# Two transformer layers on one core: seven changes to the order of work

**Profiler page.** One profiled execution on the slowest core, in us unless ns is written; L12 is line 12 of the kernel. 1 busy time (PEld: TensorE's weight loads), 2 busy tenths in 40 slices (PEclk: granted clock), 3 DMA queues, 4 the chain that ended last, 5 costly groups with the idle time before them and its releaser, 6 DMA issues.

```text
span 1099.8 us, 19294 instructions
## 1 busy us (share of the span) xinstructions
PE 1071.0 (97%) x8028; PEld 949.2 (86%) x8028; DVE 739.8 (67%) x908; ACT 512.1 (47%) x598; POOL 187.4 (17%) x153
## 2 busy tenths in 40 slices
PE   7999999999999999999999999999999999999997
PEld 7978878989899999888888888889877898888875
DVE  6868554668678788547767644678864677665465
ACT  5484323534565555446343334544753544343353
POOL 1001170000011121001333300150400022422000
PEclk9999999999999999999999999999999999999999
DMA  8543333435464555555656555644433565555551
GB/s 283 186 139 130 99 97 117 152 116 203 163 202 154 191 191 177 194 165 191 191 188 188 188 194 177 234 148 159 154 115 100 170 214 188 184 190 190 191 191 39
DMA packets 125446, 185.38 MB, mean 169 GB/s; under 512 B 3200, under 2 KB 96944, under 8 KB 125376
## 3 DMA queue, kind: packets, MB, share of 16 engines
q1 hardware_dynamic: 123264, 177.60, 49.3%
q0 software_dynamic: 1968, 6.65, 1.9%
q10 hardware_dynamic: 144, 0.13, 0.0%
HBM read 183.31 MB, written 1.05 MB: 168 GB/s over the span
## 4 chain that ended last, share of the span: by engine, by line
PE 62%; DVE 6%; ACT 1%; issue 1%; POOL 0%; POOLq 0%; DVEq 0%; ACTq 0%
PE bank L637 21%; PE bank L624 20%; PE bank L597 10%; PE bank L689 4%; DVE w_lo L1781 2%; PE bank L767 2%; DVE xbc_f L2394 1%; PE bank L1326 1%; PE bank L728 1%; PE bank L1285 1%; DVE x_both L1861 1%; PE bank L1261 1%; DVE y_lo L1828 0%; PE bank L1203 0%; PE bank L1183 0%
## 5 line engine op out<-in xcount | busy, mean ns | idle before, releaser
L1781 DVE TENSOR_TENSOR w_lo<-w_raw,w_hi 128x2048 fp32r<-128x2048 f32 x167 | 398.1, 2392 | 186.6 <-ACT w_hi L1355 186.5
L1355 ACT ACTIVATE w_hi<-w_raw 128x2048 fp32r<-128x2048 f32 x166 | 316.3, 1915 | 144.4 <-DMA w_raw<-in_ffn_w_down 87.3
L597 PE MATMUL bank<-x_both,w_hi 128*128 128x256 f32 x1280 | 232.5, 284 | 2.8 <-DVE w_lo L1781 2.8
L624 PE MATMUL bank<-x_both,w_hi 128*128 128x512 f32 x640 | 218.5, 394 | 0.0
L597 PEld LDWEIGHTS bank<-x_both,w_hi 128*128 128x128 f32 x1280 | 198.1, 190 | 4.3 <-DVE w_lo L1781 2.4
L597 PE MATMUL bank<-x_both,w_lo 128*128 128x256 f32 x640 | 181.0, 283 | 0.0
L624 PE MATMUL bank<-x_both,w_lo 128*128 128x256 f32 x640 | 166.1, 280 | 0.0
L624 PEld LDWEIGHTS bank<-x_both,w_hi 128*128 128x128 f32 x640 | 114.8, 188 | 20.7
L637 PE MATMUL bank<-w_hi,x_both 128*128 128x512 f32 x384 | 127.1, 402 | 0.0
L624 PEld LDWEIGHTS bank<-x_both,w_lo 128*128 128x128 f32 x640 | 120.5, 188 | 6.9
L597 PEld LDWEIGHTS bank<-x_both,w_lo 128*128 128x128 f32 x640 | 121.7, 190 | 0.0
(11 more groups left out here) (456 smaller groups left out, 1546.9 us busy)
## 6 DMA issues: line engine op xcount, KB each, us to landing
w_raw<-in_w_in SPq DMA_DIRECT2D x45, 1024.0 KB, 5.1
w_raw<-in_ffn_w_up SPq DMA_DIRECT2D x44, 1024.0 KB, 5.0
w_raw<-in_ffn_w_down SPq DMA_DIRECT2D x33, 1024.0 KB, 4.9
w_raw<-in_ffn_w_gate SPq DMA_DIRECT2D x22, 1024.0 KB, 5.1
w_raw<-in_w_out SPq DMA_DIRECT2D x12, 1024.0 KB, 5.0
w_raw<-in_w_branch_ret SPq DMA_DIRECT2D x4, 1024.0 KB, 5.1
w_raw<-in_ple_w_gate SPq DMA_DIRECT2D x4, 1024.0 KB, 4.8
w_raw<-in_w_branch_rw SPq DMA_DIRECT2D x2, 1024.0 KB, 4.9
```

The source lines that it names most:

```text
L597: mm = pe.matmul(dst, w[:, w_slot, c0:c0 + P], x, start=(first and n == 0), stop=(last and n == 2))
L624: mm = pe.matmul(dst, w, x, start=(k == 0 and n == 0), stop=(k == KD - 1 and n == 1))
L1355: act.activation(w_hi[:, u % RING, :], w_raw[:, u % RING, :], ACT.Copy).then_inc(hi_split, 1)
L1781: dve.tensor_tensor(w_lo[:, u % RING, :], w_raw[:, u % RING, :], w_hi[:, u % RING, :], ALU.subtract).then_inc(lo_split, 1)
```

**Starting point.**

| what | value |
|---|---|
| median of 3 runs | 1102.37 us (1101.13 to 1103.44) |
| the profiled execution | 1101.56 us, span 1099.8 us |
| TensorE matmul busy | 1071.0 us (97%) |
| TensorE weight load busy | 949.2 us (86%), beside the matmuls |
| VectorE busy | 739.8 us (67%) |
| ScalarE busy | 512.1 us (47%) |
| GpSimd busy | 187.4 us (17%) |
| mean granted TensorE clock | 0.994 of full speed |
| HBM over the span | 168 GB/s |

**Reference program.**

```python
# first layer: two mixers side by side, then a feed-forward with a short convolution
p = rms_norm(h) @ w_in
merged = sigmoid(g_rw) * (rwkv7_mixer(p_rw) @ w_branch_rw) + sigmoid(g_ret) * (retention_mixer(p_ret) @ w_branch_ret)
h = h + rms_norm(merged @ w_out)
h = h + rms_norm(conv_ffn(rms_norm(h), w_up, conv_w, conv_b, w_down))
# second layer
h = h + 0.5 * swiglu(rmsnorm(h), w_gate, w_up, w_down)
u, v, z, xbc, dt = split(rmsnorm(h) @ w_in)
ya = rmsnorm(chunked_spatial_gating(gelu(u), gelu(v)))
yb = mamba2_mixer(z, xbc, dt)                 # state space; scores = (C @ B) * decay, then scores @ x
h = h + concat(ya, yb) @ w_out
h = h + 0.5 * swiglu(rmsnorm(h), ...)
h = h + sigmoid(rmsnorm(h) @ ple_w_gate + b) * (p @ ple_w_proj)
out = rmsnorm(h)
```

**Modification.** Seven places get another order; the products stay the same, apart from the `keep_busy` work in `v`, which goes.

- State-space scores: VectorE multiplies the scores of group n+1 before it adds the result of group n.
- 64-record groups apart: a quarter unit (`f5`) stands between two groups of small matmuls in the last step of the first mixer's triangular solve.
- Convolution's early splits: ScalarE and VectorE split the fourth and fifth unit of `conv_up` ahead of the turned rows and first taps.
- Gate's second unit: pieces 0 and 1 of the last product use their second unit before the wait for the second token half.
- Retention outputs grouped: the second chunk's products with 128 rows come first, those with 64 rows after them.
- `v` by halves: its first block goes into banks 0 and 1, high products first, low ones after; the split of its second unit moves, on ScalarE ahead of the high parts of the activations, on VectorE behind the low parts.
- Weave: the numbers of quarter units in `WEAVE`, and one quarter of `WEAVE_2` behind the last transposes (`f2`).

```diff
--- before.py
+++ after.py
@@ -73,10 +73,10 @@
 
 
 WEAVE = {
-    "pm": 4, "low_rank": 4, "norms": 8, "keys": 5, "l": 4, "t0": 3, "t1": 1, "x1": 2, "t2": 1, "x2": 3,
-    "t3": 1, "x3": 2, "t4": 2, "x4": 2, "t5": 2, "x5": 2, "xa": 1, "xmv": 2, "s0": 2, "u1": 0, "s1": 4,
-    "u2": 1, "s2": 1, "u3": 1, "y": 4, "y2": 3, "yt": 3, "qk": 5, "sc0": 2, "o0": 3, "o1": 3, "stats": 6,
-    "rest0": 0, "rest1": 1,
+    "pm": 5, "low_rank": 4, "norms": 7, "keys": 5, "l": 4, "t0": 3, "t1": 1, "x1": 2, "t2": 1, "x2": 3,
+    "t3": 1, "x3": 2, "t4": 2, "x4": 2, "f5": 1, "t5": 1, "x5": 2, "xa": 1, "xmv": 2, "s0": 2, "u1": 1, "s1": 3,
+    "u2": 1, "s2": 1, "u3": 2, "y": 3, "y2": 3, "yt": 3, "qk": 4, "sc0": 2, "o0": 3, "o1": 3, "stats": 6,
+    "rest0": 0, "rest1": 2,
 }
 BEFORE = {}
 _n = 0
@@ -86,7 +86,7 @@
 assert _n == 4 * (12 + 8 + 2), _n
 
 
-WEAVE_2 = {"xs": 5, "bm": 5, "st": 6, "row": 3, "a0": 2, "a1": 2, "a2": 2, "a3": 0, "f0": 4, "f1": 3}
+WEAVE_2 = {"xs": 5, "bm": 5, "st": 6, "row": 3, "a0": 2, "a1": 2, "a2": 2, "a3": 0, "f0": 4, "f1": 2, "f2": 1}
 BEFORE_2 = {}
 _n = 0
 for _step in WEAVE_2:
@@ -951,6 +951,7 @@
                 elif j == 4:
                     mm = in_blocks(2, block(gm), token(v_rm))
                 else:
+                    fill("f5")
                     mm = against(2, b_f, pm[:, 0:4, :])
                 mm.then_inc(S("rw_f"), 1)
                 fill(f"t{j}")
@@ -1061,11 +1062,12 @@
                     pe.wait_ge(S("ret_qd"), 1)
                 for h in range(8):
                     q, t = h % 2, h // 2
-                    dst = pb[2 * m + q][:, t * P:(t + 1) * P]
-                    mm = pe.matmul(dst, sco[:, q, t, :], vr_rm[:, m, h * P:(h + 1) * P], start=True, stop=not m)
-                    if m:
-                        mm = pe.matmul(dst, qd_f[64 * q:64 * q + 64, t, :], rstate[64 * q:64 * q + 64, t, :],
-                                       start=False, stop=True)
+                    mm = pe.matmul(pb[2 * m + q][:, t * P:(t + 1) * P], sco[:, q, t, :], vr_rm[:, m, h * P:(h + 1) * P],
+                                   start=(t == 0), stop=(not m and t == 3))
+                for h in range(8 * m):
+                    q, t = h % 2, h // 2
+                    mm = pe.matmul(pb[2 * m + q][:, t * P:(t + 1) * P], qd_f[64 * q:64 * q + 64, t, :],
+                                   rstate[64 * q:64 * q + 64, t, :], start=False, stop=(t == 3))
                 mm.then_inc(S("ret_o"), 1)
                 if m == 0:
                     scores(1)
@@ -1159,22 +1161,43 @@
                     unit_r(FIRST[name] + j, None, 4, 4 * (j % 2), 8, x_hi, x_lo, ((4 + 2 * b,), (5 + 2 * b,)))
 
             u = FIRST["v"]
+
+            def v_product(i, m, k, x, w, start=False, stop=False):
+                return pe.matmul(pb[m][:, :], x[:, 4 * i + k, m * P:(m + 1) * P], w[:, (u + i) % RING, k * 512:(k + 1) * 512],
+                                 start=start, stop=stop)
+
+            def v_high(m):
+                for i in range(2):
+                    if not m:
+                        pe.wait_ge(hi_split, u + i + 1)
+                    for k in range(4):
+                        pe.wait_ge(S("norm_hi"), LO_BASE[3] + 8 * m + 4 * i + k + 1)
+                        v_product(i, m, k, x_hi, w_hi, start=(i == 0 and k == 0))
+                        if i == 0:
+                            v_product(i, m, k, x_hi, w_lo)
+
+            def v_low(m, i):
+                for k in range(4):
+                    pe.wait_ge(S("norm_lo"), LO_BASE[3] + 8 * m + 4 * i + k + 1)
+                    mm = v_product(i, m, k, x_lo, w_hi)
+                return mm
+
             pe.wait_ge(lo_split, u + 1)
-            keep_busy(2, 0)
-            pe.wait_ge(S("norm_lo"), LO_BASE[3] + 4)
-            unit_half(u, 4, 0, 0, (4,))
-            keep_busy(2, 0)
+            v_high(0)
+            v_low(0, 0)
             turn_half(3, 1)
-            keep_busy(4, 0)
+            v_low(0, 1)
+            v_high(1)
+            v_low(1, 0).then_inc(unit_used, 1)
+            v_low(1, 1)
             pe.wait_ge(lo_split, u + 2)
-            pe.wait_ge(S("norm_lo"), LO_BASE[3] + 8)
-            unit_half(u + 1, 4, 4, 0, (4,))
-            pe.wait_ge(S("norm_lo"), LO_BASE[3] + 12)
-            unit_half(u, 4, 0, 1, (5,))
-            pe.wait_ge(S("norm_lo"), LO_BASE[3] + 16)
-            unit_half(u + 1, 4, 4, 1, (5,))
+            for m in range(NHALF):
+                for k in range(4):
+                    mm = v_product(1, m, k, x_hi, w_lo, stop=(k == 3))
+            mm.then_inc(unit_used, 1)
             block("v", 1, 0)
             pe.wait_ge(S("dt_wlo"), AGAIN["dt_wlo"][1] + 1)
+            pe.wait_ge(S("uvz_free"), 1)
             for m in range(NHALF):
                 for k in range(KD):
                     both = (pb[0][:, 32 * m:32 * m + 32], x_hi, w_dt_both[:, k, :, :].rearrange("p h n -> p (h n)"))
@@ -1289,6 +1312,7 @@
             fill_2("f1")
             pe.wait_ge(S("ssm_yn"), 4)
             turn_normed(y_rm, "ssm_ytr")
+            fill_2("f2")
             out_rows("mix2_out", 16, y2_hi, y2_lo, first=4, ready=lambda j: pe.wait_ge(S("ssm_lo"), 2 * j - 6))
             up_both("ffn2", 4)
 
@@ -1331,11 +1355,14 @@
             pe.wait_ge(S("norm_lo"), LO_BASE[5] + 8)
             gate_piece(0, (0,))
             gate_piece(1, (0,))
+            pe.wait_ge(lo_split, u + 2)
+            gate_piece(0, (1,))
+            gate_piece(1, (1,))
             pe.wait_ge(S("norm_lo"), LO_BASE[5] + 16)
-            gate_piece(2, (0,))
-            gate_piece(3, (0,))
+            gate_piece(2, (0, 1))
+            gate_piece(3, (0, 1))
             for i in range(4):
-                for j in range(1, 4):
+                for j in range(2, 4):
                     if i == 0:
                         pe.wait_ge(lo_split, u + j + 1)
                     mm = gate_piece(i, (j,))
@@ -1426,11 +1453,14 @@
 
                 squares(n, 0, 0)
                 squares(n, 0, 1)
+                if n == 3:
+                    then()
                 half_hi(n, name, 0, range(4))
                 squares(n, 1, 0)
                 half_hi(n, name, 0, range(4, 8))
                 squares(n, 1, 1)
-                then()
+                if n != 3:
+                    then()
                 half_hi(n, name, 1)
 
             def out_squares(n, m):
@@ -1477,10 +1507,10 @@
             act.wait_ge(S("ret_trig"), 2)
             act.activation(trig[:, 4:6, :, :], trig[:, 2:4, :, :], ACT.Sin).then_inc(S("ret_sin"), 1)
 
-            def block_copy(b, used, dst, func):
+            def block_copy(b, used, dst, func, first_bank=4):
 
                 for m in range(NHALF):
-                    ins = act.activation(dst[:, m, :], pb[4 + 2 * (b % 2) + m][:, :], func)
+                    ins = act.activation(dst[:, m, :], pb[first_bank + 2 * (b % 2) + m][:, :], func)
                 ins.then_inc(S(used), 1)
 
             ret_dst = (q_rm, kr_rm, vr_rm[:, :, 0:512], vr_rm[:, :, 512:1024], sg_rm[:, :, 0:512],
@@ -1597,9 +1627,11 @@
 
             def conv_first_tap(j, it):
                 if it is None and j == 0:
+                    ahead(FIRST["conv_up"] + 1)
                     act.wait_ge(unit_used, FIRST["conv_up"] + 2)
                     for m in range(NHALF):
                         act.activation(gsig[:, m, 0:512], pb[4 + m][:, :], ACT.Copy).then_inc(S("rows_out"), 1)
+                    ahead(FIRST["conv_up"] + 2)
                     return
                 if it is None and j == 1:
                     act.wait_ge(S("rows_turned"), AGAIN["rows_turned"][1] + 1)
@@ -1651,7 +1683,8 @@
 
             def uvz_copy(b):
                 dst, c = blocks[b]
-                block_copy(b if b < 4 else b + 1, "uvz_free", dst[:, :, c * 512:(c + 1) * 512], ACT.Gelu if b < 4 else ACT.Silu)
+                block_copy(b if b < 4 else b + 1, "uvz_free", dst[:, :, c * 512:(c + 1) * 512], ACT.Gelu if b < 4 else ACT.Silu,
+                           0 if b == 0 else 4)
 
             ahead(FIRST["v"] - 1)
             for j in range(8):
@@ -2439,11 +2476,17 @@
             dve.wait_ge(S("ssm_offd"), 2)
             link(dve.tensor_tensor(y_rm[:, 1, :], y_rm[:, 1, :], xs_rm[:, 0, :], ALU.add))
             dve.wait_ge(S("ssm_cbc"), 1)
-            for n in range(4):
-                m, g = divmod(n, 2)
+            def scored(n):
+
                 dve.wait_ge(S("ssm_exp"), AGAIN["ssm_exp"][1] + 2 * n + 2)
                 dve.tensor_tensor(att[n % 2][:, :, :], att[n % 2][:, :, :], cb[:, n:n + 1, :].to_broadcast([P, 8, P]),
                                   ALU.mult).then_inc(S("ssm_att"), 1)
+
+            scored(0)
+            for n in range(4):
+                m, g = divmod(n, 2)
+                if n < 3:
+                    scored(n + 1)
                 behind_2(f"a{n}")
                 y = y_rm[:, m, g * 512:(g + 1) * 512]
                 dve.wait_ge(S("ssm_y"), n + 1)
```

**After the run.** Faster: a run takes 0.97% less time than it did.

The changed kernel takes 1092.36 us (median of 6 runs, 1091.86 to 1094.26) against 1102.9 us (6 runs, 1101.13 to 1107.56): a ratio of 0.9903, 95% interval 0.9887 to 0.9919, about 10.5 us less. In the profiled executions the span falls from 1099.8 to 1090.0 us, 9.8 us.

A forecast was written before the change was run, and what follows sets the result against it. TensorE, busy for 97% of the span, was taken as the bound; 1.9 + 2.0 + 1.6 + 1.2 + 2.5 + 1.0 = 10.2 us gained, about 1 us taken back by new waits, gave 1093.2 us, between 1088.5 and 1098.5 us.

The forecast's parts named there:

- Scores, 2.0 us of wait and 1.0 us of clock: Last state-space scores: multiplying before adding the group before removes a 2.0 us wait; 1.0 us returns in 42 products behind.
- the clock's term: Behind the scores' wait, 42 products take 0.258 us each against 0.235 later: 1.0 us should return if TensorE doesn't pause.
- Convolution, 1.9 us: Start of the convolution's projection: splitting one weight unit earlier on both engines removes TensorE's 1.9 us wait for its low part.
- Retention outputs, "nothing in net": Grouped retention outputs: the forecast added nothing in net for them.
- Weave and the pause between 64-record groups, 1.6 us won: Between two groups of small matmuls, a quarter unit fills a 1.6 us pause; the weave adds nothing in net.
- `v`, 2.5 us: First block of `v`: without the filler and with high products first, 2.5 us less than the 14.9 us before.
- Gate, 1.2 us: Last product: TensorE's 1.2 us wait for the second token half is filled by 2.8 us of its second unit.
- New waits, 1 us off: New waits may take back about 1 us, since a split moved ahead delays taps and activations by about 2 us.
- The way to end slower: Moved splits and thinner weave: waits of 2 to 3 us in four places, lower clock, nothing won: 1108 us; slower, chance 0.04.

**Why the prediction was right, and where its terms were not.**

The forecast was 9.2 us less; 10.5 us by the medians and 9.8 us in the span were measured. The main cause is that TensorE, busy for 97% of the span, stood still or was slowed at four places that the reorder removed: products with 128 and 64 rows in turn in the retention outputs (3.6 us, shown by grouping them alone), VectorE's late state-space scores (1.9 to 4.0 us, with and without a lower clock behind the wait, shown by three traces with the old order), a late weight part in the convolution's projection (1.6 us by putting the late splits back, 3.1 us between the traces of before and after, where the clock differed too), and `v` (1.2 us, by putting its old order back). The forecast had a mechanism for three of these four. That the total came out close is partly luck: it left out the retention outputs, and counted gains for the weave and the gate that did not come, and these errors are of opposite sign.

- **Scores, 2.0 us of wait and 1.0 us of clock: the wait right, the clock by chance.** With the old order the wait was 2.01 us each time. Where the granted clock fell behind it (0.91 and 0.83 over 20 us) the old order cost 3.4 and 4.0 us, and where it stayed at 1.00, in the kernel with only the retention outputs grouped, 1.9 us. The forecast read the clock's term from one execution in which it had fallen.
- **Convolution, 1.9 us: right.** With the late splits back the wait was 1.93 us and 1.6 us were lost; 0.4 us are spent on a wait for the next unit in the changed kernel. The kernel before lost 1.5 us more there because its clock also fell (0.91 over 20 us), which the forecast didn't count.
- **Retention outputs, "nothing in net": the largest mis-sized term.** The kernel before needed 6.57 us for 32 records, 0.41 us for each step, where grouped they follow at about 0.1 us and take 3.03 us. The forecast didn't look at those rows: a busy engine does not show up in a list of waits.
- **Weave and the pause between 64-record groups, 1.6 us won: wrong.** The pause went from its place, but others of 1.0 and 0.8 us opened; and waits of 2.3 us (turned rows for the retention scores, which now have one quarter unit less ahead of them) and 1.8 us (a low weight part) came with it. The wait of 2.3 us stands in all five traces with the new numbers and in none with the old ones. The convolution's projection starts 1.7 us later in the mean of these five than in the two traces with the old numbers and grouped outputs, so the new numbers won nothing and cost 1 to 2 us; the spread of 3.4 us among the five leaves the size open. The step that failed is that a quarter unit put into one gap is free: there are 88, and each was taken out of another gap.
- **`v`, 2.5 us: right on TensorE, half of it carried.** TensorE needed 12.2 in place of 14.7 us for the first block, but with the old `v` back only 1.2 us were lost by the state-space convolution, where VectorE's time-step chain sets the start. One instruction of that chain ended 0.03 to 0.07 us after GpSimd's last gating row product, in the kernel before, in the changed one and with the old `v` back.
- **Gate, 1.2 us: wrong at the end.** TensorE's wait went and its last product came 1.85 us earlier, but with the old order back the end moved by 0.05 us. The forecast took the wait on the busiest engine as a wait on the path to the end. Pieces that finish closer together queue on VectorE, which adds, scales and sums them.
- **New waits, 1 us off: about as large as was set, but not where.** The 0.5 us behind the scores (weights on the way) is in two of five traces with the new order of the scores, and 0.4 us are in the convolution; the rest is in the weave. The way to end slower, waits of 2 to 3 us in four places and nothing won, was seen at one place, the 2.3 us in the weave.

Left over: 0.8 us in the second feed-forward, which no edit touches (below), and 0.7 us between the medians' difference and the spans'.

**What to carry to other kernels.**

A list of waits misses time in which the engine counts as busy: look for rows whose step is longer than that of their like, such as matmuls with different row counts in turn. A wait on the bottleneck engine near the end, or ahead of a chain on other engines, is worth only what that chain lets through; look first at who has idle time behind it. Filler work of a fixed amount is moved, not gained, so each gap that gives some must be costed too.

**What the runs showed of the hardware that was not expected.**

- The lower clock is not tied to a place, nor to a wait. With the same wait of 1.9 us in the convolution, the kernel before had a granted clock of 0.91 over 20 us and the changed kernel with the convolution's late splits put back had 1.00. With the same wait of 2.0 us at the scores it was 0.91, 0.83 and 1.00 in three kernels. So one trace doesn't price a clock term, and part of the gain between two traces is chance.
- A lower clock can cost nothing where a wait follows. Between 56 and 76 us three of the five traces with the new weave had 0.91, and TensorE then waited 0.2 to 0.5 us for a low weight part; the two with 1.00 waited 1.8 us at the same place. The next step of the mixer started at 71.96 to 72.26 us in the three and at 72.32 and 72.43 us in the two. With the old weave, where no such wait follows, it started at 69.37 us with 1.00 and at 70.66 and 70.74 us with 0.91.
- The second feed-forward's products run at two paces at full clock. The chain shows 544 of them in 95.20 us in the kernel before; in the changed kernel, with start, time and count:

```profile
884.26 94.52 PE bank L624 x544
```

0.7% less. The changed kernel with the old order of the scores kept this pace, and the five other kernels measured had 95.20 us, though no edit touches this loop. What sets it stays open.
- Whether the pauses with nothing shown among 64-record groups come from fetching instructions was not tried. They moved with the order of the groups (1.6 us at one group before; 1.0 and 0.8 us at two others after), and they also differ among kernels whose first mixer is the same: 1.8 us in all in the changed kernel, but with the old `v` put back no such pause is among TensorE's waits in the first mixer.
